# GpSimd moves 32x32 blocks that VectorE turned in place: the queries of a neighborhood attention and the first chunk of three FFNs

## The edit

A transposition of a tile of 128 partitions is split into two steps: DVE turns every 32x32 block where it stands, with instructions over all 128 partitions and 512 columns, and GpSimd then copies the blocks to their places.

In f1, f2 and f3 (not f0), chunk 0's `hs` is turned into `hB` by one DVE instruction right behind `gated(0)`, before the three `lo`, and GpSimd copies it to `hT` with 16 copies of 32x128 elements (`first_blocks_pool`). PE's four transposes of that chunk go, in each of the three FFNs. ACT and DVE then read `hT` in SBUF in place of PSUM.

In the neighborhood attention, Q is turned in `qblk` by four DVE instructions of 128x512, one behind each `lo` of chunk 2 (`q_turn_dve`), and GpSimd copies it into `qB` with 32 copies of 32x256 elements, in runs of 16 (`q_move_pool`). PE's 16 transposes of Q and the 16 scaled copies of ACT and DVE go. The scale moves to the copies of K. PE waits for the last copy (`s_qtd`) before chunk 5; `na_values`, on SP and on POOL, waits for it too, as `qblk` lies where it writes.

```diff
@@ -700,16 +703,27 @@
                 return
             eng.wait_ge(s_used, used(n0 + 8 + j) - RING + RING * c)
 
-        def by_tensor(c):
-
-            return isinstance(c, int) and c in (0, NCH - 1)
+        def by_tensor(c, f):
+
+            return isinstance(c, int) and (c == NCH - 1 or (c == 0 and f == 0))
+
+        def first_blocks_pool(pool, f):
+
+            pool.wait_ge(s_hb, f)
+            for i in range(4):
+                for q in range(4):
+                    ins = nc.gpsimd.tensor_copy(
+                        hT[32 * q:32 * q + 32].rearrange("p j (t c) -> p j t c", t=NT)[:, :, :, 32 * i:32 * i + 32],
+                        hB[32 * i:32 * i + 32].rearrange("p t (j c) -> p j t c", j=2)[:, :, :, 32 * q:32 * q + 32])
+            ins.then_inc(s_ht, 1)
+            pool.wait_ge(s_ht, NCH * f + 1)
 
         def ffn_pe(pe, f, n0, r, nr, mid=None):
             b = NCH * f
 
             def hidden_t(c):
                 pe.wait_ge(s_hc, 2 * b + 2 * c + 2)
-                if not by_tensor(c):
+                if not by_tensor(c, f):
                     return
                 for j in range(2):
                     for t in range(NT):
@@ -789,6 +803,9 @@
                     ins.then_inc(s_ht, 1)
             lo(dve, n0 + RING)
             gated(0, Y)
+            if f >= 1:
+                dve.wait_ge(s_hc, 2 * b + 2)
+                nc.vector.transpose(hB[:], hs[:]).then_inc(s_hb, 1)
             for j in range(1, UP):
                 lo(dve, n0 + RING + j)
             hidden(0, 0)
@@ -925,9 +942,6 @@
             for bk in range(4):
                 if which == 1 and kind != "na":
                     pe.wait_ge(s_qta, 2 * m + bk + 1)
-                if which == 1 and kind == "na":
-                    pe.wait_ge(s_qte, 2 * bk + 2)
-                    pe.wait_ge(s_qtd, 2 * bk + 2)
                 for p in (2 * bk, 2 * bk + 1):
                     c0 = qk_cols(kind, p)[which]
                     for t in range(NT):
@@ -1153,22 +1167,28 @@
                 normal(2)
                 normal(3)
 
-        def by_query(hh, p):
-            rows, cols = slice(hh * HD, (hh + 1) * HD), slice((p % 2) * S, (p % 2 + 1) * S)
-            return (qB[rows, p, :, rows].rearrange("p b (g c) -> p b g c", g=GR),
-                    ps[rows, Y + p // 2, cols].rearrange("p (g b c) -> p b g c", g=GR, b=4))
-
-        def na_q_act(act):
-            for p in range(8):
-                act.wait_ge(s_qt, 8 + p // 2 + 1)
-                out_, in_ = by_query(0, p)
-                nc.scalar.activation(out_, in_, ACT.Copy, scale=HD ** -0.5).then_inc(s_qte, 1)
-
-        def na_q_dve(dve):
-            for p in range(8):
-                dve.wait_ge(s_qt, 8 + p // 2 + 1)
-                out_, in_ = by_query(1, p)
-                nc.vector.tensor_scalar(out_, in_, HD ** -0.5, None, ALU.mult).then_inc(s_qtd, 1)
+        def q_turn_dve(dve, j):
+
+            t, c = j // 2, slice((j % 2) * 512, (j % 2 + 1) * 512)
+            if j == 0:
+                dve.wait_ge(s_nar, NAP)
+                dve.wait_ge(s_qa, 6 + 2)
+                dve.wait_ge(s_qv, 6 + 2)
+            nc.vector.transpose(qblk[:, t, c], qkv[:, t, c]).then_inc(s_qb, 1)
+
+        def q_move_pool(pool):
+
+            pool.wait_ge(s_kz, 4)
+            for t in range(NT):
+                pool.wait_ge(s_qb, 2 * t + 2)
+                for i in range(4):
+                    for q in range(4):
+                        c0 = (q // 2) * HD + (2 * t + i // 2) * 16
+                        ins = nc.gpsimd.tensor_copy(
+                            qB[32 * q:32 * q + 32, :, 2 * (i % 2):2 * (i % 2) + 2, c0:c0 + 16],
+                            qblk[32 * i:32 * i + 32, t].rearrange("p (a b c) -> p a b c", a=8, c=16)[:, :, 2 * q:2 * q + 2])
+            ins.then_inc(s_qtd, 1)
+            pool.wait_ge(s_qtd, 1)
 
         def by_column(rows, bk):
             return (kT[rows, 2 * bk:2 * bk + 2, :].rearrange("p a (c g) -> p a g c", g=GR),
@@ -1176,16 +1196,17 @@
 
         def na_k_act(act):
             for bk in range(4):
-                act.wait_ge(s_qt, 8 + 4 + bk + 1)
-                nc.scalar.copy(*by_column(slice(HD, P), bk)).then_inc(s_kta, 1)
+                act.wait_ge(s_qt, 8 + bk + 1)
+                nc.scalar.activation(*by_column(slice(HD, P), bk), ACT.Copy, scale=HD ** -0.5).then_inc(s_kta, 1)
 
         def na_k_dve(dve):
             for bk in range(4):
-                dve.wait_ge(s_qt, 8 + 4 + bk + 1)
-                nc.vector.tensor_copy(*by_column(slice(0, HD), bk)).then_inc(s_ktv, 1)
+                dve.wait_ge(s_qt, 8 + bk + 1)
+                nc.vector.tensor_scalar(*by_column(slice(0, HD), bk), HD ** -0.5, None, ALU.mult).then_inc(s_ktv, 1)
 
         def na_values(eng, half, tile):
 
+            eng.wait_ge(s_qtd, 1)
             eng.wait_ge(s_qa, 6 + 5 + half)
             eng.wait_ge(s_qv, 6 + 5 + half)
             c = slice(half * 512, (half + 1) * 512)
@@ -1542,6 +1563,7 @@
                 rstd(steps, ro[:, g % 2, c], sso[:, g % 2, c], P).then_inc(s_ro, 1)
             post_pool(pool, steps, 1, 1.0)
             pre_pool(pool, steps, 2)
+            first_blocks_pool(pool, 1)
             pool.wait_ge(s_nab, 16 * 64)
             pool.wait_ge(s_win, 16)
             for i in range(NAP):
@@ -1550,15 +1572,18 @@
                 nc.gpsimd.tensor_tensor(v, v, win[:, 2 * (i % 2):2 * (i % 2) + 2], ALU.add).then_inc(s_nar, 1)
             post_pool(pool, steps, 2, 0.5)
             pre_pool(pool, steps, 3)
+            first_blocks_pool(pool, 2)
             post_pool(pool, steps, 3, 0.5)
             pre_pool(pool, steps, 4)
             pool.wait_ge(s_rx, 5)
             nc.gpsimd.memset(qB[0:HD, :, :, HD:P], 0.0).then_inc(s_kz, 1)
             nc.gpsimd.memset(qB[HD:P, :, :, 0:HD], 0.0).then_inc(s_kz, 1)
+            q_move_pool(pool)
             for half in range(2):
                 na_values(pool, half, 1)
             post_pool(pool, steps, 4, 1.0)
             pre_pool(pool, steps, 5)
+            first_blocks_pool(pool, 3)
             post_pool(pool, steps, 5, 0.5)
 
             pool.dma_start(bgate, b_gate_2.rearrange("a b c -> a (b c)").broadcast_to([P, 2 * D])).then_inc(s_aux2, 16)
@@ -1607,8 +1632,6 @@
                 for e in range(4):
                     tops_act(act, n0 + UP * e)
                     evac_act(act, 1, n0, e, r, IN_ORDER)
-                    if e == 2:
-                        na_q_act(act)
                 tops_act(act, n0 + UP * 4, range(2))
                 na_k_act(act)
                 tops_act(act, n0 + UP * 4, range(2, UP))
@@ -1751,10 +1774,11 @@
 
             def na_qkv_dve(n0, r):
                 for e in range(4):
-                    tops_dve(dve, n0 + UP * e)
+                    for j in range(UP):
+                        tops_dve(dve, n0 + UP * e, range(j, j + 1))
+                        if e == 2:
+                            q_turn_dve(dve, j)
                     evac_dve(dve, 1, n0, e, r, IN_ORDER)
-                    if e == 2:
-                        na_q_dve(dve)
                 tops_dve(dve, n0 + UP * 4, range(2))
                 na_k_dve(dve)
                 tops_dve(dve, n0 + UP * 4, range(2, UP))
@@ -1994,15 +2018,13 @@
                 first_chunk(pe, n0, r)
                 for e in (1, 2):
                     chunk_pe(pe, 1, n0, e, range(UP))
-                pe.wait_ge(s_qa, 6 + 2)
-                pe.wait_ge(s_qv, 6 + 2)
-                qk_turn(pe, 1, "na", 0)
                 chunk_pe(pe, 1, n0, 3, range(UP))
                 chunk_pe(pe, 1, n0, 4, range(2))
                 pe.wait_ge(s_qa, 6 + 4)
                 pe.wait_ge(s_qv, 6 + 4)
                 qk_turn(pe, 1, "na", 1)
                 chunk_pe(pe, 1, n0, 4, range(2, UP))
+                pe.wait_ge(s_qtd, 1)
                 pe.wait_ge(s_kta, 4 + 3)
                 pe.wait_ge(s_ktv, 4 + 3)
                 chunk_pe(pe, 1, n0, 5, range(1))
```

More of the change, by code:

```diff
@@ L133, in build @@
         hT = qkv[:, 1, 0:512].rearrange("p (j s) -> p j s", j=2)
+        hB = qkv[:, 1, 512:1024].rearrange("p (t c) -> p t c", t=NT)
         ug = qkv[:, 0, 1024:2048].rearrange("p (t c) -> p t c", t=NT)
@@ L141, in build @@
         qB = qo[:].rearrange("p (a w k) -> p a w k", a=8, w=4)
+        qblk = aux[:, 4096:6144].rearrange("p (t c) -> p t c", t=NT)
         exw = ex[:].rearrange("p b c (q k) -> p (b c) q k", q=2)
@@ L212, in build @@
         s_vw = [sem(f"window_values_landed{i}") for i in range(4)]
-        s_qtd = sem("qT_second_head_ready")
-        s_qte = sem("qT_first_head_ready")
+        s_qtd = sem("queries_moved")
+        s_qb = sem("query_blocks_transposed")
+        s_hb = sem("first_blocks_transposed")
         s_nab = sem("bias_landed")
@@ L737, in hidden @@
                 rows_used(act, n0, c, j)
-                nc.scalar.copy(thi[:, j], ps[:, Z + 2 + j, 0:S] if by_tensor(c) else hT[:, j]).then_inc(s_hth, 1)
```

(9 more changed lines are left out.)

## What the kernel has to compute

```
def _swiglu(x, wg, wu, wd):
    return (jax.nn.silu(x @ wg) * (x @ wu)) @ wd          # d_ff 2816
...
h = h + FFN_RES * _rmsnorm(_swiglu(_rmsnorm(h, g[0]), ...), g[1])
...
q, k, v = jnp.split(h @ w_in, 3, axis=-1)                  # neighborhood attention, 16 heads of 64
sc = jnp.einsum('bqhd,brqjhd->bhqrj', q_row, k_win) * scale    # scale = 64 ** -0.5
p = softmax(sc + bias)
o = einsum('bhqrj,brqjhd->bqhd', p, v_win)
```

## The kernel as it stood

| what | us |
|---|---|
| median of 3 runs (lowest to highest) | 1381.49 (1381.14 to 1382.19) |
| the profiled execution, its own time | 1380.59 |
| span of the profiled execution | 1378.8 |
| PE busy | 1360.5 (99%) |
| DVE busy | 1033.5 (75%) |
| ACT busy | 752.2 (55%) |
| POOL busy | 123.9 (9%) |

### Profiler output for the unedited kernel

The page is one execution under the profiler, slowest core; times in us unless marked ns, Lnnn a source line. Parts: engine busy times, 40 slices in busy tenths (PEclk is TensorE's granted clock), DMA queues, the critical chain, the costliest instruction groups (busy, mean ns, idle before and its releaser), DMA issues.

```text
span 1378.8 us, 20693 instructions
## 1 busy us (share of the span) xinstructions
PE 1360.5 (99%) x6401; PEld 1128.6 (82%) x6401; DVE 1033.5 (75%) x1807; ACT 752.2 (55%) x1293; POOL 123.9 (9%) x184
## 2 busy tenths in 40 slices
PE   9999999999999999999999899999999999999999
PEld 7888878878888878888888788888788898888887
DVE  6888876777888878888767878888758767676664
ACT  7444465666444464444566764444645565665553
POOL 2322210011111000000011100000103000000000
DMA  9866747315656646556555346656574613565551
GB/s 299 255 206 205 225 142 249 114 40 180 211 187 195 202 144 223 193 185 198 195 200 190 116 152 215 195 190 208 167 238 145 199 47 127 179 203 185 178 184 42
DMA packets 192313, 248.44 MB, mean 180 GB/s; under 512 B 17130, under 2 KB 130038, under 8 KB 192131
## 3 DMA queue, kind: packets, MB, share of 16 engines
q1 hardware_dynamic: 188704, 242.35, 54.2%
q0 software_dynamic: 3440, 5.36, 1.6%
q10 hardware_dynamic: 115, 0.05, 0.0%
HBM read 244.40 MB, written 1.18 MB: 178 GB/s over the span
## 4 chain that ended last, share of the span: by engine, by line
PE 94%; DVE 3%; ACT 1%; issue 1%; DMA 0%; SPq 0%; ACTq 0%; DVEq 0%
PE ps L289 26%; PE ps L291 26%; PE ps L290 26%; PE ps L326 2%; PE ps L316 2%; PE ps L319 2%; PE ps L982 1%; PE ps L416 1%; PE ps L418 1%; PE ps L417 1%; PE ps L341 1%; PE ps L1018 1%; PE ps L1355 1%; PE ps L935 1%; PE ps L371 1%
## 5 line engine op out<-in xcount | busy, mean ns | idle before, releaser
L282 DVE TENSOR_TENSOR wlo<-raw,whi 128x1024 fp32r<-128x1024 f32 x450 | 543.7, 1226 | 201.1 <-ACT whi L274 199.0
L274 ACT CAST whi<-raw 128x1024 fp32r<-128x1024 f32 x450 | 465.4, 1051 | 298.2 <-PE ps L291 288.1
L289 PE MATMUL ps<-whi,xhi 128*128 128x512 f32 x1188 | 466.5, 393 | 0.3 <-DVE xlo L520 0.3
L291 PE MATMUL ps<-whi,xlo 128*128 128x512 f32 x1188 | 462.7, 389 | 0.0
L290 PE MATMUL ps<-wlo,xhi 128*128 128x512 f32 x1188 | 462.3, 389 | 0.0
L291 PEld LDWEIGHTS ps<-whi,xlo 128*128 128x128 f32 x1188 | 223.0, 188 | 46.9
L289 PEld LDWEIGHTS ps<-whi,xhi 128*128 128x128 f32 x1188 | 223.1, 188 | 45.7 <-issue 0.5
L290 PEld LDWEIGHTS ps<-wlo,xhi 128*128 128x128 f32 x1188 | 223.1, 188 | 45.4
L785 DVE STREAM_TRANSPOSE qkv<-qkv 32x128 f32<-32x128 f32 x576 | 174.2, 302 | 8.0
L289 PE MATMUL ps<-whi,thi 128*128 128x512 f32 x384 | 150.3, 392 | 0.0
L291 PE MATMUL ps<-whi,tlo 128*128 128x512 f32 x384 | 149.5, 389 | 0.0
(11 more groups left out here) (226 smaller groups left out, 1263.0 us busy)
## 6 DMA issues: line engine op xcount, KB each, us to landing
raw<-in_ffn_wg_dram SPq DMA_DIRECT2D x176, 256.0 KB, 3.2
raw<-in_ffn_wu_dram SPq DMA_DIRECT2D x176, 256.0 KB, 3.9
raw<-in_ffn_wd_dram SPq DMA_DIRECT2D x176, 256.0 KB, 2.7
raw<-in_w_ffn_up_dram SPq DMA_DIRECT2D x88, 256.0 KB, 3.5
raw<-in_w_in_dram SPq DMA_DIRECT2D x80, 256.0 KB, 3.3
raw<-in_diff_w_in_dram SPq DMA_DIRECT2D x48, 256.0 KB, 3.0
raw<-in_na_w_in_dram SPq DMA_DIRECT2D x48, 256.0 KB, 3.1
raw<-in_w_ffn_down_dram SPq DMA_DIRECT2D x44, 256.0 KB, 3.1
```

Source lines behind the costliest of these rows:

```text
L274: nc.scalar.copy(whi[:, s], raw[:, s]).then_inc(s_hi, 1)
L282: nc.vector.tensor_tensor(wlo[:, s], raw[:, s], whi[:, s].bitcast(F32), ALU.subtract).then_inc(s_lo, 1)
L289: nc.tensor.matmul(outs[t], ahi[:, c], whi[:, s, i], start=start, stop=False)
L291: last = nc.tensor.matmul(outs[t], alo[:, c], whi[:, s, i], start=False, stop=stop)
```

## On the chip

Change in run time: +0.69%.

The median of the changed kernel is 1390.46 us against 1381.74 for the kernel before: a ratio of 1.0069 with a 95% interval of 1.0057 to 1.0082, or 8.7 us more. The profiled execution's span went from 1378.8 to 1388.6 us. Of these 9.8 us, 0.8 had already passed when f1's chunk 1 began (331.87 before, 332.69 after), ahead of everything that the change touches; 9.0 us belong to it.

What follows compares the result with a forecast made beforehand. TensorE, busy 99%, was taken to bound the kernel. FFNs +9.0 and Q -0.5 make +8.5 us on the profiled 1380.59, so 1389.1; the runs' median lies 0.9 higher: 1390 us. Range 1379 to 1403, the forecast's own 1386 to 1400.

Steps and rivals of the forecast that it cites:

- The saved transposes: On TensorE: four transposes gone save 0.46 us in each of three FFNs, 16 at Q save 1.76; 3.14 in all.
- The seam: Between chunks 0 and 1 of an FFN, copies delay ACT and DVE; f2's gating ends at T+15.94, 2.34 us late.
- E: End of GpSimd's 16 copies at an FFN seam, put at T+9.98 in f2; gating in time up to T+7.6.
- T: Start of chunk 1's first matmul in an FFN, from which seam times are counted; 515.16 us in f2 before.
- The shutting out: GpSimd and VectorE's two-operand SBUF subtractions exclude each other; one copy gets in between two subtractions of 1.23 us.
- The net loss of each FFN: At the FFN seams: f2 loses 1.88 us, f1 and f3 3.15 each, f1 0.85 more; together +9.0.
- The bias additions' 0.85: In f1, three GpSimd additions behind the copies, 0.62 us of exclusive time each, meet DVE's chain: 0.85 us more.
- Q: In the neighborhood attention: transposes save 1.76 us, GpSimd's 32 copies lack 1.3 before chunk 5; net -0.5 us.
- (c): Rival: GpSimd copies have a large fixed cost; 1452 us if all is fixed, 1406 for a quarter; chance 0.12.
- (a): Rival: copies slip through unheld, E at T+6.4 in f2, T+7.7 in f1 and f3; 1378.4 us; chance 0.12.
- (b): Rival: no visible change, copies slip through in part or cost 0.35 us without being held up; 1383.4 us; chance 0.17.
- (d): Rival: GpSimd keeps the port for its whole queue, E at T+7.5; 1386 us; chance 0.59 together with the forecast.

Runs made afterwards that it cites:

- the queries alone: Changed kernel with the FFNs' part undone, only the attention's queries going by VectorE and GpSimd: 1379.33 us against 1381.49 for the kernel before, ratio 0.9986.
- half-blocks kernel: Changed kernel, but in f1 to f3 GpSimd moves 8 blocks, VectorE the other 8 before its subtractions, gating wait one unit later: 1379.45 us, ratio 0.9985.
- half-blocks kernel with late additions: The half-blocks kernel, but GpSimd's 16 bias additions in f1 wait for 12 more units of TensorE each: 1377.96 us, ratio 0.9975.
- half-blocks kernel with the early wait: The half-blocks kernel, but TensorE's wait for chunk 1's gating stands in its old place, between the two down units: 1384.59 us, ratio 1.0019.
- kernel with the late gating wait: Changed kernel, but in f1 to f3 TensorE waits for chunk 1's gating one unit later, behind chunk 0's second down unit: 1385.52 us, ratio 1.0029.
- subtractions-first kernel: Changed kernel, but in f1 to f3 VectorE does its three subtractions before the block turn: 1393.89 us, ratio 1.009.

## Looking back

### Why the prediction was right, point by point

The forecast was 1390.0 us, by the mechanism of the seam; the result is 1390.46. The mechanism is shown: the queries alone are a gain, and the half-blocks kernels, without the waits at the seams, are faster than the kernel before. That the number came within 0.5 us is luck: the FFNs lost 1.8 us more than forecast, and Q gained 1.3 more.

- **The saved transposes**, 0.46 us at each FFN and 1.76 at Q: 1.79 at Q in the run with the queries alone, 0.5 in the stretch f1 of the half-blocks kernel with late additions. Right.
- **The seam.** E, the end of GpSimd's copies, was forecast at T+9.98 and is T+10.4 in f2. A copy of 128 elements was mis-sized: 0.33 us from start to start, not 0.24, and the copies do not overlap, as the forecast took them to (each spans 0.28). The shutting out was over-sized in the other direction: VectorE's three subtractions took 3.64 us with the copies between them, where 3 x 1.23 + 2 x 0.24 = 4.2 was summed. So E too is near by two errors that cancel. Behind E the order of the queues held: 6.0 us to the end of the gating, forecast 5.96.
- **The net loss of each FFN** was forecast somewhat too small. f1 lost 4.5 us (187.76 - 183.29; forecast 3.15 + 0.85). f2 lost 2.6 (forecast 1.88): its chunk 1 began 5.3 us later than before, ScalarE's copy of Q's second chunk, behind f2, 7.9 later (710.53 before, 718.39 after). f3 lost 3.8 (forecast 3.15; from its chunk 1 to the end, 566.5 us against 562.7). The sum is 10.8, forecast 9.0. Of the 0.7 us that are missing in f2, 0.4 are the later E and 0.2 the unit behind the second wait, which takes 2.89 us in place of 2.72. The bias additions' 0.85 measured 0.71.
- **Q** is the term that failed: -0.5 forecast, -1.79 measured. A copy of 256 elements costs 0.436 us from start to start, not 0.48, and each of the 8 subtractions beside them lengthened one copy by 0.98 us (1.37 in place of 0.39) and not by 1.23: 32 x 0.436 + 8 x 0.98 = 21.8 us, measured 21.71, in the 25.7 that there were. The scale on K's copies cost nothing, as taken: 3.8 us on VectorE as before. Rival (c) had a grain of truth: from 0.33 for 128 and 0.436 for 256 elements an estimate of 0.22 us is fixed, if the two forms, whose tiles and strides differ, cost the same per element; that is too little to decide.
- **The rivals.** (a) and (b), copies that slip through, fall with the 1.19 us beside each subtraction. (d), GpSimd keeping the port, falls with one copy to each subtraction. The Trainium skill's best case of about 1.8 cycles per element at 1.2 GHz (GPSIMD Engine Reference, section 3.1) makes an estimate of 0.19 and 0.38 us; the copies' own spans are 0.28 and 0.39, so it is met at the large size and not at the small one.

What the forecast did not weigh is that 5.2 of the 10.4 us of waiting were for a semaphore that stood one unit earlier than its data was needed.

### What to carry to other kernels

When work is moved off the engine that bounds the kernel, follow not only when the moved result is ready but what stands behind the waiting instruction in every queue: in f2 TensorE waited 0.6 us for `tlo`, which is made of the blocks, and had waited 2.4 us in all by the next wait. Before such a move, look whether each wait of the bounding engine stands where its data is first needed. In this kernel GpSimd's copies belong beside VectorE's block transposes and not beside its two-operand subtractions, in pieces small enough to finish there.

### What the runs showed that was not expected

**Behind a short standstill TensorE's granted clock fell to half.** In the profiled execution of the half-blocks kernel with the early wait, TensorE stood still for 2.3 us in f1 until the gating, and from the fourth matmul behind it on they came every 0.43 us in place of 0.227. By stretches (us, busy time of each engine, granted clock, DMA):

```profile
348.00:350.00 2.00, 0.74 (x3) 0.59 (x4) 2.00 (x4) 0.03 (x1) 0.00 (x0) 0.93 0.73 213
350.00:352.00 2.00, 2.00 (x6) 1.59 (x5) 1.93 (x7) 0.00 (x0) 0.00 (x0) 0.50 1.05 316
352.00:354.00 2.00, 2.00 (x8) 1.60 (x7) 1.96 (x4) 0.10 (x1) 0.05 (x1) 0.72 0.98 322
354.00:356.00 2.00, 2.00 (x11) 1.65 (x10) 1.89 (x8) 0.96 (x1) 0.69 (x1) 1.00 0.92 325
```

The granted clock is 0.50 (1.2 in place of 2.4 GHz) for about 3 us, after an idle stretch; stretch f1 was 187.22, 3.9 us over the half-blocks kernel's, for a wait of 2.3. The kernel with the late gating wait shows the same in f3, behind a wait of 1.9 us (0.50 from 833 to 835), and the subtractions-first kernel in f1 and f3, behind waits of 3.7 and 3.0 us (0.50 from 348 to 350 and from 840 to 842). In the last it cost next to nothing: the slow matmuls ran in time that TensorE would have spent waiting for the gating, and that wait is gone in f1 and 0.6 us in place of 1.8 in f3. The changed kernel has waits of that length, 2.6 and 1.9 us, and its granted clock is 1.00 there in the profiled execution. What decides is open.

Where no second wait hides it, the price shows in the times. The kernel with the early wait took 1381.8 to 1382.4 us in its three executions with a mean granted clock of 1.000 and 1384.0 to 1386.0 in the seven at 0.999; the first are 2.4 to 2.9 us above the half-blocks kernel, as its forecast said. The kernel with the late gating wait took 1383.5 and 1384.7 at 1.000, 1385.3 to 1386.7 at 0.999. That is most of their scatter of 3 to 4 us, and a sum of waits leaves it out.

**The price of shutting out fell on GpSimd.** Each copy beside a subtraction lost 0.9 us, VectorE's three subtractions together 0.14 (3.64 in place of 3.50).

**Open.** The neighborhood attention took 0.8 to 1.4 us longer in the three half-blocks executions (78.6 to 79.2 us from K's transposes to f3's chunk 1, 77.8 before), with no instruction changed there. TensorE's wait for ScalarE's `aT` grew in these three, to 2.4 to 3.1 us from the 1.9 of every other execution, which is most of it; why `aT` came late no run shows.
